# A decoder trunk's input projection: five counting rounds in four units where it was three in two, and its table four units later

## The chip, the cores and the metric

The kernel runs on one core of a Trainium2 chip. The metric is the device time of one execution in microseconds (us). A core has TensorE (PE, matrix products), VectorE (DVE), ScalarE (ACT), GpSimd (POOL) and SyncE (SP, which here issues DMAs and waits), and 16 DMA engines. Each engine runs its own list of instructions in order; they wait for each other by semaphores.

## What is computed

One inference step of a decoder trunk of two layers, for a prompt of 1024 tokens and 8 samples of 8 tokens each. Each layer normalises its rows, projects them once (`w_in`), runs three groups of heads side by side, projects their outputs and ends with a SwiGLU feed-forward part. The change touches the choice of keys for the samples' sparse attention:

```python
def sample_dsa(q, k, v, iq, ik, iw, ck, cv, cik, page_table):
    ...
    n_sel = min(TOPK_MAX, L // 4)          # 256 of 8200 keys
    ...
    sc = index_scores(iq, iw, ik_all, key_pos[None, :] <= q_pos[:, None])
    vals, idx = lax.top_k(sc, n_sel)
    ...
    return sparse_attend(q, k_sel, v_sel, jnp.isfinite(vals))

def token_mixers(h, l, pos, mstate, shift0, S0, attn_fn, p):
    ...
    proj = h @ p['w_in'][l]
```

## The kernel before

`stage_front` runs once per layer. It multiplies the normalised rows with `w_in`. The work is cut into 72 **units** (0 to 71), each one block of columns of `w_in` by one tile of 128 rows. There are eight blocks of columns: the index keys, index queries, queries, keys with values (K/V), two of the RWKV part and two of the mLSTM part. The ninth tile holds the 64 sample rows; its units are done as two halves side by side (line 491) and are shorter. From unit 36 on the blocks are: 36 to 44, 45 to 53, 54 to 62 and 63 to 71; in each the first (36, 45, 54, 63) is the sample unit. K/V units are 27 to 35. A unit is eight **slices** (`slice_of`), one per 128 rows of `w_in`. PE writes it into one of two PSUM banks, ScalarE evicts it (`evict`, lines 628 to 631), and SyncE stores it (`store_plain`). PE may begin unit u when unit u-2 is evicted. For the units up to 35 there is more: VectorE rotates them (`rotate`), PE transposes them (`turn_out`, line 534, at the end of PE's step u for unit u-2), and VectorE copies the transposes out (line 717) at the end of its own step.

Beside the projection runs the samples' search. The 8200 scores of each of 64 sample rows lie in `s`, two halves on 128 partitions. The 256th largest is found bit by bit, in 32 rounds (0 to 31). In a **round** VectorE counts half of the columns that reach the candidate (`count`, line 749) while ScalarE does the other half with a sign function (`sign`, line 645). PE adds the partitions' counts (`add_counts`, line 526). VectorE then decides on the bit and makes the next candidate (`settle` and `select`, lines 754 to 790).

The order is written out by hand. `ROUND_AT` says after how many slices PE makes each round's addition; `place_of(k)` turns that into a unit and a slice. In VectorE's step u the rounds placed in unit u come first, then the rotation of unit u-1, then the copy of unit u-2's transposes. `signs_before(u)` says which sign passes ScalarE makes ahead of the eviction of unit u. Before, three rounds lie in every two units, after slices 5, 11 and 16, from unit 33 on; round 31 is in unit 54.

After the rounds come an exact count of all columns, and the table. `EXACT` = 55 is the unit behind which PE adds up that count (line 584). `TABLES` = 56: from there VectorE makes masks and running sums (lines 797 to 818). PE adds behind unit 57 (lines 587 and 588) and behind unit `RANKED` = 64 (lines 599 and 600), and VectorE writes the final ranks into `area` (line 825). In its step `TABLED` = 66 SyncE stores two small tables of page counts and two tables of ranks, 64 x 4096 words each (line 394):

```python
                    if u == TABLED:
                        store_tables()
                all_stored(NU - 1)
                sp.wait_ge(out_stored, 64)
                sp.wait_ge(fixed, 160)
```

The last lines are near the end of SyncE's part: `all_stored` waits for every unit's store, and the next line for the tables'. The profile puts these waits at SyncE's last line, 443. A barrier of all engines ends the stage. The next stage reads the tables back (lines 1869 and 1874).

Of the kernel before, what the change touches and what calls it, by code (L numbers as in the profile page):

```python
# [18 lines left out]
KT = D // P  # L19
# [141 lines left out]
def stage_front(nc, l, io, sc, const, nT):  # L161

    first = l == 0
# [31 lines left out]
    COUNT0 = ENDED + 1  # L195
    BITS = 31
# [1 line left out]
    SHARE = N // 2  # L198
    HELD = 65535

    ROUND_AT = (5, 11, 16)

    def place_of(k):

        two, n = divmod(k, len(ROUND_AT))
        u, slice_end = divmod(KT * 2 * two + ROUND_AT[n], KT)
        return (COUNT0 + u - 1, KT) if slice_end == 0 else (COUNT0 + u, slice_end)

    rounds_at = {}
    for k_ in range(BITS + 1):  # L210
        u_, end_ = place_of(k_)
        rounds_at.setdefault(u_, []).append((end_, k_))

    def signs_before(u):

        two, second = divmod(u - COUNT0, 2)
        first = len(ROUND_AT) * two + 2 * second
        return range(first, min(first + (1 if second else 2), BITS + 1)) if u >= COUNT0 else ()

    EXACT = place_of(BITS)[0] + 1  # L220
    TABLES = EXACT + 1
    RANKED = TABLES + 8
# [13 lines left out]
    with Stage(nc) as st:  # L236
# [65 lines left out]
        with nc.Block() as block:  # L302
# [300 lines left out]
            def _(act):  # L603
# [43 lines left out]
                def step(u):  # L647
                    if first and 1 <= u < TILES - 1:
                        square(u + 1)
                    if first and 2 <= u < TILES:  # L650
                        turn_in(u)
                    for J in pieces(u)[:-1]:
                        piece(J)
                    for k in signs_before(u):
                        sign(k)
                    evict(u)
                    for J in pieces(u)[-1:]:
                        piece(J)
# [3219 lines left out]
def build(nc, io):  # L3878
# [14 lines left out]
    with ExitStack() as ctx:  # L3893
        const = {}
        for name, shape in (("ident", [P, P]), ("eps", [P, 1]), ("ones", [P, P]), ("lneps", [P, 1]),
                            ("masks", [P, NMASK, P])):
            const[name] = ctx.enter_context(nc.sbuf_tensor("c_" + name, shape, F32))
        const["lrow"] = ctx.enter_context(nc.sbuf_tensor("c_lrow", [P, 1], F32))
        const["new_bias"] = ctx.enter_context(nc.sbuf_tensor("c_new_bias", [NS, NS + 1], F32))
        const["slots"] = ctx.enter_context(nc.sbuf_tensor("c_slots", [P, NSLOT], F32))  # L3900
        stage_start(nc, io, sc, const)
        def turned_rows():
            return nc.sbuf_tensor("nT", [P, KT, ROWS], F32, allow_name_mangling=True)

        with turned_rows() as nT:
            stage_front(nc, 0, io, sc, const, nT)
        for l in range(DEPTH):
            stage_attend_mix(nc, l, io, sc, const)
            with Stage(nc) as both:
                rows = RwkvRows(both)  # L3910
                stage_samples(nc, l, io, sc, const, rows)
                stage_prompt_mix(nc, l, io, sc, const, rows)
            with turned_rows() as nT:
                stage_mix_ffn(nc, l, io, sc, const, nT)
                if l + 1 < DEPTH:
                    stage_front(nc, l + 1, io, sc, const, nT)
# [94 lines left out]
```

## Time and profile before

| | us |
|---|---|
| median of 3 runs | 5799.68 (5795.87 to 5804.31) |
| profiled execution, its own time | 5798.44 |
| its span in the trace | 5796.3 |
| PE busy | 4906.6 (85%) |
| VectorE busy | 2954.7 (51%) |
| ScalarE busy | 1518.7 (26%) |

Times in the trace count from the start of the span. The first layer's search lies at about 336 to 501 us and the second's at 3211 to 3376; the projection stages end at about 611 and 3487 us. "x20" in a timeline means twenty records of one kind in a row. A product in float32 leaves two records, so a slice of an ordinary unit is two and one of a sample unit four. In a releaser's brackets stands how long the engine was idle before the row, and who ended it.

### The profile page before, as it was taken

Reading aid. Unit: us, or ns where it says so; the run is one execution under the profiler, and the core shown is the slowest. Engines: PE = TensorE matmul, PEld = TensorE weight load, DVE = VectorE, ACT = ScalarE, POOL = GpSimd, SP = SyncE. Lnnn points to the kernel's source line nnn. Section 1 sums busy time; section 2 is a strip of 40 time slices with the busy share of each in tenths; the row PEclk is TensorE's granted clock in tenths of the full one; section 3 lists DMA queues with packets and bytes.
Section 4 is the critical chain, followed back from the end, with each engine's and each line's share of the span. In section 5 each row is a group of like instructions: output and inputs, shape, how many; then the busy total and the mean of one; then the engine's idle time right before and its main releaser. Section 6 shows DMA issues by size and latency. Waiting matters only on the chain. (4 is left out here: it accounts for less than half of the span.)

```text
span 5796.3 us, 59972 instructions
## 1 busy us (share of the span) xinstructions
PE 4906.6 (85%) x22450; PEld 3134.3 (54%) x22474; DVE 2954.7 (51%) x6746; ACT 1518.7 (26%) x2877; POOL 298.4 (5%) x328
## 2 busy tenths in 40 slices
PE   5999777586688899989989996756766988999999
PEld 3344444455565488874443444435555655888643
DVE  2255454476874377760021545545778744777400
ACT  1232123257353100000012412233673521000000
POOL 1000232000000000001000002320000000000000
PEclk9999666576699999999989995565766999999999
DMA  8732432310002311227234324332100032111221
GB/s 287 248 102 79 122 101 84 79 31 17 11 24 89 123 55 65 67 91 276 79 102 130 113 77 115 104 98 54 31 17 21 17 115 102 67 60 67 83 69 52
DMA packets 372580, 510.47 MB, mean 88 GB/s; under 512 B 69779, under 2 KB 277205, under 8 KB 363637
## 3 DMA queue, kind: packets, MB, share of 16 engines
q1 hardware_dynamic: 325188, 367.15, 20.1%
q0 software_dynamic: 29696, 134.24, 7.2%
q10 hardware_dynamic: 17408, 5.25, 0.4%
q8 instruction: 181, 2.97, 0.2%
q14 instruction: 107, 0.87, 0.0%
HBM read 367.61 MB, written 149.08 MB: 89 GB/s over the span
## 5 line engine op out<-in xcount | busy, mean ns | idle before, releaser
L493 PE MATMUL pp<-w_in,nT 128*128 128x512 f32 x1792 | 803.2, 599 | 0.0
L493 PEld LDWEIGHTS pp<-w_in,nT 128*128 128x128 f32 x1792 | 330.0, 191 | 387.2 <-issue 387.1
L3509 PE MATMUL x<-nT,wgu 128*128 128x272 f32 x2112 | 510.7, 395 | 14.7 <-DMA wgu<-in_w_gate 14.7
L3739 PE MATMUL pm<-w_down,hT 128*128 128x512 f32 x1024 | 448.3, 596 | 28.5 <-DMA hT<-scratch_hT 28.5
L3509 PEld LDWEIGHTS x<-nT,wgu 128*128 128x128 f32 x2112 | 404.5, 192 | 99.7 <-DMA wgu<-in_w_gate 15.5
L3509 PE MATMUL x<-n_sum,w_sum 128*128 128x272 f32 x1408 | 341.4, 396 | 12.6 <-DVE n_sum L3568 12.6
L3739 PEld LDWEIGHTS pm<-w_down,hT 128*128 128x128 f32 x1024 | 195.3, 191 | 272.5 <-issue 272.5
L1904 POOL DMA_INDIRECT kv_sel<-in_cache_kv,kv_idx x256 | 247.3, 966 | 1412.5 <-DVE kv_idx L2048 1175.4
L3592 DVE RECIPROCAL exp_neg<-one_more 128x544 f32<-128x544 f32 x88 | 312.7, 3553 | 3.0
L3509 PEld LDWEIGHTS x<-n_sum,w_sum 128*128 128x128 f32 x1408 | 270.2, 192 | 69.7 <-issue 13.4
L3805 DVE TENSOR_TENSOR x_tile<-pm,x_tile 128x512 f32<-128x512 f32 x32 | 22.2, 693 | 538.2 <-PE pm L3739 538.2
L1541 ACT ACTIVATE area<-score,cand 128x640 f32<-128x640 f32 (+3 forms) x256 | 250.2, 979 | 97.6 <-DVE cand L1710 92.5
L717 DVE COPY tT<-p_turn 128x512 f32<-128x512 f32 (+2 forms) x72 | 37.8, 525 | 367.0 <-PE p_turn L534 334.6
L1915 PE MATMUL bank<-page_ranks,page_of_slot 64*128 64x130 f32 x512 | 142.3, 424 | 82.5 <-DVE slot_page L2040 53.5
L2039 DVE TENSOR_SCALAR_CACHE_REDUCE seen<-bank,c_slots 128x128 f32<-128x128 f32 x256 | 89.4, 349 | 222.7 <-PE bank L1915 146.3
L3779 ACT ACTIVATE xn<-x_tile 128x1024 f32<-128x1024 f32 x18 | 19.0, 1057 | 693.1 <-DVE x_tile L3805 656.0
L631 ACT ACTIVATE proj<-pp 128x512 f32<-128x512 f32 (+1 forms) x130 | 70.8, 545 | 478.2 <-PE pp L493 440.9
L3539 ACT ACTIVATE exp_neg<-hT 128x544 f32<-128x544 f32 x88 | 57.8, 657 | 481.1 <-DVE hT L3573 290.3
L1915 PEld LDWEIGHTS bank<-page_ranks,page_of_slot 64*128 64x128 f32 x512 | 108.4, 293 | 130.6 <-issue 130.4
L3532 ACT ACTIVATE first_product<-x 128x544 f32<-128x544 f32 x44 | 27.5, 624 | 558.0 <-PE x L3509 558.0
L3739 PE MATMUL pm<-w_down_rest,hT 128*128 128x512 f32 x384 | 170.0, 592 | 0.0
L3509 PE MATMUL x<-nT,w_sum 128*128 128x272 f32 x704 | 168.5, 392 | 0.0
(716 smaller groups left out, 8526.7 us busy)
## 6 DMA issues: line engine op xcount, KB each, us to landing
scratch_pages<-page_quarters POOLq DMA_DIRECT2D x32, 1024.0 KB, 8.6
area<-scratch_pages SPq DMA_DIRECT2D x64, 512.0 KB, 5.7
w_in<-in_w_in SPq DMA_DIRECT2D x14, 2048.0 KB, 8.6
scratch_hT<-hT SPq DMA_DIRECT2D x44, 544.0 KB, 2.9
wgu<-in_w_gate SPq DMA_DIRECT2D x22, 1024.0 KB, 5.4
wgu<-in_w_up SPq DMA_DIRECT2D x22, 1024.0 KB, 5.4
hT<-scratch_hT SPq DMA_DIRECT2D x16, 1408.0 KB, 8.1
w_down<-in_w_down SPq DMA_DIRECT2D x16, 1024.0 KB, 15.4
```

What stands on the lines that cost most here:

```text
L493: ins = pe.matmul(pp[u % 2][:, 0:cw], nT[:, k, t * P:(t + 1) * P], w[:, k, 0:cw], start=(k == 0), stop=(k == KT - 1))
L631: act.activation(pr[u % PR][:, 0:cw], pp[u % 2][:, 0:cw], ACT.Copy).then_inc(chunk_out, 1)
L717: dve.tensor_copy(tT[u % 2][:, 0:n, :], ptx[:, 0:n, :]).then_inc(turned_out, 1)
L1541: act.activation(rank[:, off[i]:off[i] + width(i)], acc[:, off[i]:off[i] + width(i)], ACT.Sign, bias=cand[:, n:n + 1].bitcast(F32), scale= ...
L1904: pool.indirect_dma_start(kv[n % RING][:, f, :], None, table, bass.IndirectOffsetOnAxis(ap=k_idx[:, token(n), f:f + 1], axis=0)).then_inc( ...
L1915: ins = pe.matmul(p_found[:, f, :], pick[n // 2 % 2][halves[n % 2], f * P:(f + 1) * P], rk[halves[n % 2], n // 2, :], start=True, stop=True)
L2039: chain(dve.tensor_scalar(seen[:, :], p_found[:, f, 0:PAGE], r1_col[:, f:f + 1], 0.0, ALU.is_lt, ALU.add, accum_out=off[:, token(n), f:f + ...
L3509: ins = pe.matmul(out[:, j, :], left[:, k, :], right[:, k, j * QN:(j + 1) * QN], start=(k == 0), stop=(k == HK - 1))
L3532: act.activation(p1[:, :, :], bank(M, P1), ACT.Copy).then_inc(p1_r, 1)
L3539: act.activation(e[n % 2][:, :, :], quarter(p, q), ACT.Exp, scale=-1.0).then_inc(exped, 1)
L3592: chain(dve.reciprocal(e[b][:, :, :], sg[:, :, :]))
L3739: ins = pe.matmul(pm[b][n][:, :], h[b][:, k, :], weights(k, slice(n * 512, (n + 1) * 512)), start=(k == 0), stop=(k == FT - 1))
```

## The change

The table of places has five rounds for every four units (32 slices), after slices 6, 13, 19, 26 and 32, where it had three for two. `slices_to` is new and gives the slice of a round. The list of sign passes is now worked out from it: the pass of round k stands ahead of the eviction of the unit in which the slice behind round k-1 lies. Everything else follows from `place_of`: round 31 is in unit 58, `EXACT` is 59, `TABLES` 60, `RANKED` 68 and `TABLED` 70. In the changed file the lines from there on have numbers four higher.

```diff
@@ -198,24 +198,28 @@
-    ROUND_AT = (5, 11, 16)
+    SPAN = 4
+    ROUND_AT = (6, 13, 19, 26, 32)
+
+    def slices_to(k):
+
+        spans, n = divmod(k, len(ROUND_AT))
+        return KT * SPAN * spans + ROUND_AT[n]
 
     def place_of(k):
 
-        two, n = divmod(k, len(ROUND_AT))
-        u, slice_end = divmod(KT * 2 * two + ROUND_AT[n], KT)
+        u, slice_end = divmod(slices_to(k), KT)
         return (COUNT0 + u - 1, KT) if slice_end == 0 else (COUNT0 + u, slice_end)
 
-    rounds_at = {}
+    rounds_at, signs_at = {}, {}
     for k_ in range(BITS + 1):
         u_, end_ = place_of(k_)
         rounds_at.setdefault(u_, []).append((end_, k_))
+        signs_at.setdefault(COUNT0 + (slices_to(k_ - 1) + 1) // KT if k_ else COUNT0, []).append(k_)
 
     def signs_before(u):
 
-        two, second = divmod(u - COUNT0, 2)
-        first = len(ROUND_AT) * two + 2 * second
-        return range(first, min(first + (1 if second else 2), BITS + 1)) if u >= COUNT0 else ()
+        return signs_at.get(u, ())
```

PE, units 34, 35 and the sample unit 36, before (L526 is a round's addition, L534 the transposes; in this list a slice is one instruction, or two of the sample unit's):

```order
L493 MATMUL pp_154<-w_in_107,nT 128x512 x3
L526 MATMUL p_score<-counts,c_masks 128x2
L493 MATMUL pp_154<-w_in_107,nT 128x512 x5
L526 MATMUL p_score<-counts,c_masks 128x2
L534 MATMUL p_turn<-c_ident,proj_117 128x128 x2
L493 MATMUL pp_155<-w_in_107,nT 128x512 x5
L526 MATMUL p_score<-counts,c_masks 128x2
L493 MATMUL pp_155<-w_in_107,nT 128x512 x3
L534 MATMUL p_turn<-c_ident,proj_118 128x128 x2
L491 MATMUL pp_154<-w_in_108,nT 64x256 x6
L526 MATMUL p_score<-counts,c_masks 128x2
L491 MATMUL pp_154<-w_in_108,nT 64x256 x10
```

The same three units in the changed kernel:

```order
L497 MATMUL pp_154<-w_in_107,nT 128x512 x5
L530 MATMUL p_score<-counts,c_masks 128x2
L497 MATMUL pp_154<-w_in_107,nT 128x512 x3
L538 MATMUL p_turn<-c_ident,proj_117 128x128 x2
L497 MATMUL pp_155<-w_in_107,nT 128x512 x3
L530 MATMUL p_score<-counts,c_masks 128x2
L497 MATMUL pp_155<-w_in_107,nT 128x512 x5
L538 MATMUL p_turn<-c_ident,proj_118 128x128 x2
L495 MATMUL pp_154<-w_in_108,nT 64x256 x4
L530 MATMUL p_score<-counts,c_masks 128x2
L495 MATMUL pp_154<-w_in_108,nT 64x256 x12
```

Unit 34 has one round instead of two, after slice 5 instead of 3 and 8; unit 35 has its round after slice 3 instead of 5; unit 36 has its first after two slices instead of three, and its second at the end as before.

SyncE, the end of the stage, before:

```order
L325 DMA scratch_pa<-proj1_116 128x512
L389 DMA scratch_page_counts<-iq_all_133 64x33
L390 DMA scratch_page_counts<-iq_all_133 64x32
L394 DMA scratch_ranks<-area_125 64x4096 x2
L325 DMA scratch_pa<-proj2_117 128x512
L325 DMA scratch_pa<-proj3_118 128x512
L325 DMA scratch_pa<-proj4_119 128x512
L325 DMA scratch_pa<-proj0_115 128x512
L325 DMA scratch_pa<-proj1_116 128x512
L302 UNCONDITIONAL_BRANCH
```

And in the changed kernel:

```order
L329 DMA scratch_pa<-proj4_119 128x512
L329 DMA scratch_pa<-proj0_115 128x512
L393 DMA scratch_page_counts<-iq_all_133 64x33
L394 DMA scratch_page_counts<-iq_all_133 64x32
L398 DMA scratch_ranks<-area_125 64x4096 x2
L329 DMA scratch_pa<-proj1_116 128x512
L306 UNCONDITIONAL_BRANCH
```

Five stores of units stood behind the table's; now one does.

## Rows read from the trace of the kernel before

**Rows 1.** The page, costliest group: busy us, mean ns of one, idle before.
```profile
L493 PE MATMUL pp<-w_in,nT 128*128 128x512 f32 x1792 | 803.2, 599 | 0.0
```

**Rows 2.** Waits of PE, 335.8 to 500.9 us: us in total, times, longest.
```profile
PE p_score L526 <- DVE area L749: 5.2, 4, 2.2
```

**Rows 3.** Windows: length, busy us of PE, PEld, DVE, ACT, POOL; granted clock, DMA.
```profile
335.85:500.88 165.03, 159.81 (x493) 75.96 (x492) 109.53 (x236) 80.65 (x90) 0.00 (x0) 0.99 0.36 125
```

**Rows 4.** Timeline of PE, layer 2, units 34 to 38: start, us, what, idle before.
```profile
3218.28 2.74 PE L493 MATMUL pp<-w_in,nT 128*128 128x512 f32 x6
3221.96 0.38 PE L526 MATMUL p_score<-counts,c_masks 128*128 128x2 f32 x2 [0.94 <-DVE area L749]
...
3234.38 1.52 PE L491 MATMUL pp<-w_in,nT 128*64 128x256 f32 x12
3238.09 0.59 PE L526 MATMUL p_score<-counts,c_masks 128*128 128x2 f32 x2 [2.20 <-DVE area L749]
3238.61 3.78 PE L491 MATMUL pp<-w_in,nT 128*64 128x256 f32 x20
...
3250.13 2.74 PE L493 MATMUL pp<-w_in,nT 128*128 128x512 f32 x6
3253.94 0.38 PE L526 MATMUL p_score<-counts,c_masks 128*128 128x2 f32 x2 [1.07 <-DVE area L749]
```

**Rows 5.** Timeline of PE, layer 2, ordinary units and the sample unit 45.
```profile
3258.56 0.28 PE L526 MATMUL p_score<-counts,c_masks 128*128 128x2 f32 x2
3258.70 4.54 PE L493 MATMUL pp<-w_in,nT 128*128 128x512 f32 x10
3263.08 0.28 PE L526 MATMUL p_score<-counts,c_masks 128*128 128x2 f32 x2
3263.22 5.40 PE L493 MATMUL pp<-w_in,nT 128*128 128x512 f32 x12
...
3301.77 0.28 PE L526 MATMUL p_score<-counts,c_masks 128*128 128x2 f32 x2
3301.98 2.38 PE L491 MATMUL pp<-w_in,nT 128*64 128x256 f32 x20
3305.37 0.38 PE L526 MATMUL p_score<-counts,c_masks 128*128 128x2 f32 x2 [1.01 <-DVE area L749]
```

**Rows 6.** Timeline of DVE, layer 2, unit 34.
```profile
3218.49 0.42 DVE L717 COPY tT<-p_turn 128x256 f32<-128x256 f32 x1 [3.19 <-PE p_turn L534]
...
3221.82 0.08 DVE L749 DVE_READ_ACCUMULATOR area<-s,cand 128x1 f32 x1
```

**Rows 7.** Timeline of DVE, layer 2, the end of the table.
```profile
3435.92 0.15 DVE L821 COPY c_new_bias<-p_score 64x1 f32<-64x1 f32 x1 [17.41 <-PE p_score L600]
...
3436.34 2.35 DVE L825 TENSOR_SCALAR area<-s,limits 128x4096 f32<-128x4096 f32 x1
```

**Rows 8.** Timeline of SP's DMA issues: layer 1's end of stage, then layer 2's.
```profile
576.92 1.23 SPq L394 DMA_DIRECT2D scratch_ranks<-area  x2
582.23 27.79 SPq L325 DMA_DIRECT2D scratch_pa<-proj  x5
613.38 2.40 SPq L1874 DMA_DIRECT2D page_counts<-scratch_page_counts  x4
...
3452.02 2.30 SPq L394 DMA_DIRECT2D scratch_ranks<-area  x2
3457.33 27.79 SPq L325 DMA_DIRECT2D scratch_pa<-proj  x5
```

**Rows 9.** Line 394's four stores: first and last start; issue to landing.
```profile
L394 SPq DMA_DIRECT2D scratch_ranks<-area x4: 589/597/1662, 576.9 to 3453.7; - x4
DMA to landing us min/median/max: 7.0/9.9/11.7
```

**Rows 10.** DMA engines' busy tenths in 40 slices of 582 to 592 us.
```profile
DMA  9000097293996369988898225543220299500000
```

**Rows 11.** SP's waits, 609 to 615 us: us in total, times, longest.
```profile
SPq L443 <- DMA scratch_pa<-proj: 1.5, 1, 1.5
```

## The prediction

> **What bounds the kernel now.** I read the page first. TensorE (PE) is the engine that carries the time, and its costliest group is the input projection, line 493 [rows 1]. All of the change lies in that projection stage, which runs once per layer. There the question is which wait ends last, so I asked for the waits of PE in the search's stretch alone. In 165.03 us [rows 3] it waits 5.2 us, four times, always for VectorE's count [rows 2]; layer 2 has the same row. So at most about 10 us of the span are waits that a slower pace of rounds could remove.
>
> Next I read PE's timeline around each wait. The four are 0.94 us in unit 34, 2.20 in unit 36, 1.07 in unit 38 and 1.01 in unit 45 [rows 4, 5] (0.94 + 2.20 + 1.07 + 1.01 = 5.22). Everywhere else the round is ready in time: from round to round through ordinary units there are ten matmul records, 4.54 us, and no idle time [rows 5]. Each slice of an ordinary unit is two records, 5.40 - 4.54 = 0.86 us; of a sample unit four, 2.38 / 5 = 0.46 us [rows 5]. PE already runs at its full 2.4 GHz level through nearly all of the stretch (granted 0.99) [rows 3].
>
> The waits have two causes, and the change treats them differently. **In unit 45** the bound is the loop itself: count, total, settle, next count. It takes 3305.37 - 3301.77 = 3.60 us [rows 5], and five sample slices fill only 2.38. **In units 34, 36 and 38** it is the order on VectorE. In the K/V units VectorE ends a unit with the copy of PE's transposes (line 717), which PE makes only after its unit. The next round's count starts behind that copy: it ends at 3221.90, and PE goes on at 3221.96, 3.68 us after it began unit 34 at 3218.28 [rows 4, 6]. In unit 38 the same takes 3253.94 - 3250.13 = 3.81 us. A first round asked for after slice 3 (2.6 us) waits; after slice 5 (4.3 us) it doesn't.
>
> **The change part by part.** Number of rounds: 32 in either kernel, with the same instructions; all PE work is there as before. A round costs PE 0.23 us (3263.08 - 3258.56 = 4.52 us from count to count, where five slices take 4.3) and does so wherever it stands. That part is nothing.
>
> The pace in ordinary units: 5.33 slices per round become 6.4. No wait stood there, so nothing is gained.
>
> The K/V units, by the new table. Unit 34's round moves from slice 3 to slice 5: its wait goes, with about 0.1 us of exposed weight load (the count's record is 0.38 us instead of 0.28). Unit 35's only round moves from slice 5 to slice 3: the same wait appears there. These two cancel. Unit 38's first round moves from slice 3 to 5: -1.07 - 0.1 = -1.2 us. Unit 36 is the awkward one. It is a sample unit, and its round moves from slice 3 to slice 2. The count is ready at the same 3.7 us after the unit's start (3238.09 - 3234.38) [rows 4], so one slice, 0.46 us, moves from before the wait to behind it. The wait grows to 2.66 us and the unit becomes 0.46 us longer. The trace has something more there: after the wait of 2.20 us the 20 records take 3.78 us, where unit 45 takes 2.38, and the count's record 0.59 instead of 0.38 [rows 4, 5]: PE has fallen to the 1.2 GHz level and has come back before the unit ends. The four records that are added behind the wait cost 0.46 us at full clock and up to 0.84 at half. I take 0.46, since the 20 records already outlast the slow part.
>
> Unit 45: six sample slices instead of five stand before its round: -0.46 us. In unit 54 the gap is 2 ordinary and 5 sample slices, 4.0 us, over 3.60: still no wait. Sum per layer: -1.2 + 0.46 - 0.46 = -1.2 us, **-2.4 us for both** (from -1.5, with unit 36 all at half clock, to -3).
>
> ScalarE: its evictions of units 34, 35 and 37 stand behind a sign pass that waits for the next unit's candidate, as that of unit 33 does before. They end about 4 us into the next unit, and PE needs them only at the unit after (6.9 us). Cover enough. VectorE's exact count and the table's passes (lines 777 to 818) move by four units with the PE steps that they serve, at the same distances: seven units, one of them a sample unit, from line 587 to line 599 in either kernel. VectorE idles 17.41 us there [rows 7]. Nothing.
>
> **The table's store is where the price is.** It is issued in SyncE's step 70 instead of 66. The stage has 72 units (0 to 71), so only one unit's store follows it. Its data is ready in time (line 825 ends at 3438.7, three units ahead of the issue) [rows 7]. The issue stands just behind the store of unit 66; the next unit's store follows at 582.23 and 3457.33, 5.3 us later [rows 8]. In the changed kernel that next store is the last of the stage, so each time read relative to it can be carried over. The two table stores of 1 MB land 7.0 to 11.7 us after their issue [rows 9]. The second one of layer 1, issued at 577.5, lands at 589.2, and bytes flow until 589.5 (in quarter microseconds from 582, the pause at the thirty-first digit; what follows it is unit 68's store) [rows 10]. That is 7.3 us after the next unit's store. In layer 2 it is issued at 3453.7 and lands at 3465.4, 8.1 us after. Today the last unit's store is issued at 582.23 + 27.79 - 0.32 = 609.7, and SyncE is done 1.5 us after 610.02, so 1.8 us behind the issue; 1.9 us of barriers follow until 613.38 [rows 8, 11]. The end of the stage moves from 1.8 to 7.3 us after that issue in layer 1 and to 8.1 in layer 2: 5.5 + 6.3 = **+11.8 us**. No work covers it: all engines stand in the barrier, and the next stage reads this table. From one side, if both stores landed in the 7.0 us of the first, it would be 0.5 us per layer, about +1; from the other, if the last unit's store moved only behind the table, 1.8 us more each, about +15.5. I take the middle because it is the reading of the same three stores in the same order. Below nothing it cannot go, since SyncE waits for these stores in either case.
>
> The Trainium skill ("DMA: Bandwidth & Descriptors", section "Anatomy of one DMA — SWDGE (gpsimd) path") fits a DMA's time as 2.0 us plus the bytes at 436 GB/s, for transfers issued on the other path. By that estimate both stores together would be done in 6.8 us, and the sum would be near the lower bound instead. This trace does not agree: the second lands after 11.6 us.
>
> **Sum.** The profiled execution: 5798.4 - 2.4 + 11.8 = 5807.8 us. It lies 1.2 us under the median of the runs (5799.7), so 5809.0 as a median: +9.4 us, +0.16%. A measurement of this kernel tells about 0.2% (11.6 us) from no change, so this is just inside it.
>
> **The rivals.**
> (a) *The last store queues behind the table.* Place: the end of the stage, on the DMA engines. Price: +15.5 - 2.4 = 13.1 us, 5812.8, slower by 0.23%. It decides once the end moves by over 14 us for both layers. Against it: in layer 1 all three stores' bytes are through by 589.5. For it: layer 2's stores land later.
> (b) *PE's clock.* The longer wait in unit 36 leaves PE at 1.2 GHz into unit 37. Six ordinary slices at half speed are 5 us per layer: 5819. For it: the fall is in rows 4 already. Against: it is over within 20 records there.
> (c) *The tail is short.* Both stores land in about 7 us: -2.4 + 1 gives 5798.3, no change.
> (d) *The waits all go,* unit 36's too with its slow clock (4.1 us more than its plain length), and the tail costs nothing: -7.8 us per layer, 5784, faster by 0.27%. Against it stands the table of rounds itself: units 35 and 36 still ask too early.
> That the change doesn't do what it says: it does spread the rounds, but at the units that wait it mostly moves them; this is in the forecast.
>
> **How the numbers follow.** Forecast 0.65, (a) 0.18, (b) 0.07, (c) 0.07, (d) 0.03. The forecast's own spread, 5804 to 5813, crosses the bound of 5811.3; I give a tenth of all to that side. Slower by over 0.2%: 0.18 x 0.8 + 0.07 + part of the forecast = 0.28; faster 0.03; within 0.2%: 0.69. The range runs from (c) to between (a) and (b): 5798 to 5816.
>
> **What would show it.** In the new profile the search stretch has waits of about 0.9 us in unit 35, 2.7 in unit 36 and 0.55 in unit 45, none in 34 and 38; PE's stretch from unit 33 to the last unit's end is 1.2 us shorter. Between the last unit's store and the next stage's first DMA there are 9 to 10 us instead of 3.7, ended by the table's store. If that gap is 4 to 5 us, the tail is wrong; if over 11, (a) is right; if unit 37 is over 8 us, (b).

## The result and the profile after

The changed kernel takes 5808.26 us (median of 22 runs, 5798.89 to 5814.75), the kernel before 5799.65 us (22 runs, 5793.56 to 5810.62). The ratio is 1.0014, with a 95% interval of 1.0008 to 1.002: slower by 8.6 us. The interval excludes 1, so the loss is real, and it is under the 0.2% that the prediction called no change. The median lies 0.7 us from the predicted 5809.0. The interval alone is some 7 us wide (4.6 to 11.6 us), so that closeness is partly luck.

The waits of TensorE (PE) in the first layer's search, as in [rows 2]; layer 2 has the same row. In the changed file the lines are four higher.

```profile
PE p_score L530 <- DVE area L753: 4.3, 3, 2.6
```

The timeline of PE in layer 2, units 34 to 37 and, in the last two rows, unit 45; the counterpart of [rows 4, 5]:

```profile
3230.61 4.46 PE L497 MATMUL pp<-w_in,nT 128*128 128x512 f32 x10
3234.90 0.28 PE L530 MATMUL p_score<-counts,c_masks 128*128 128x2 f32 x2
...
3237.92 2.74 PE L497 MATMUL pp<-w_in,nT 128*128 128x512 f32 x6
3241.73 0.38 PE L530 MATMUL p_score<-counts,c_masks 128*128 128x2 f32 x2 [1.07 <-DVE area L753]
...
3246.66 1.08 PE L495 MATMUL pp<-w_in,nT 128*64 128x256 f32 x8
3250.37 0.38 PE L530 MATMUL p_score<-counts,c_masks 128*128 128x2 f32 x2 [2.63 <-DVE area L753]
3250.69 4.50 PE L495 MATMUL pp<-w_in,nT 128*64 128x256 f32 x24
...
3255.61 5.32 PE L497 MATMUL pp<-w_in,nT 128*128 128x512 f32 x12
...
3312.99 2.81 PE L495 MATMUL pp<-w_in,nT 128*64 128x256 f32 x24
3316.37 0.38 PE L530 MATMUL p_score<-counts,c_masks 128*128 128x2 f32 x2 [0.57 <-DVE area L753]
```

Unit 34 has no wait any more, unit 35 has one of 1.07 us, unit 36 one of 2.63, unit 45 one of 0.57; the one in unit 38 is gone. Behind the long one the 24 records of unit 36 take 4.50 us; in unit 45 the same 24 take 2.81. The window of one microsecond in the middle of them has a granted clock of 0.50, which is the 1.2 GHz level (columns as in [rows 3]):

```profile
3252.00:3253.00 1.00, 1.00 (x8) 0.51 (x6) 1.00 (x1) 1.00 (x1) 0.00 (x0) 0.50 0.83 227
```

From 3255 us on, which is before unit 37, it is 1.00 again. Four waits of 5.2 us have become three of 4.3.

The end of the stage on SyncE's queue, layer 1 and layer 2, the counterpart of [rows 8]:

```profile
609.66 1.24 SPq L398 DMA_DIRECT2D scratch_ranks<-area  x2
614.97 0.33 SPq L329 DMA_DIRECT2D scratch_pa<-proj  x1
624.34 2.39 SPq L1878 DMA_DIRECT2D page_counts<-scratch_page_counts  x4
...
3490.72 1.23 SPq L398 DMA_DIRECT2D scratch_ranks<-area  x2
3496.04 0.33 SPq L329 DMA_DIRECT2D scratch_pa<-proj  x1
3505.37 2.39 SPq L1878 DMA_DIRECT2D page_counts<-scratch_page_counts  x4
```

And SyncE's waits between 614 and 626 us (us in total, times, longest), where [rows 11] had one of 1.5 us for the unit's store:

```profile
SPq L444 <- DMA scratch_ranks<-area: 6.7, 1, 6.7
SPq L447 <- DMA scratch_pa<-proj: 0.5, 1, 0.5
```

The long wait at the end of the stage is now the one for the rank tables. Behind it the last unit's own store costs another 0.5 us.

Two stretches hold the whole change, and I read them in every kernel below. The **stretch** runs from the start of the pair of transpose records at the end of PE's step 32 to the issue of the last unit's store; the **gap** from there to the next stage's first DMA.

| layer 1 / layer 2, us | stretch | gap |
|---|---|---|
| before | 274.13 / 274.10 | 3.68 / 3.64 |
| changed | 272.98 / 273.02 | 9.37 / 9.33 |
| difference | -1.15 / -1.08 | +5.69 / +5.69 |

Together 9.2 us, where the medians show 8.6. The profiled execution of the changed kernel is a long one (5814.75 us) and lies 16.3 us over that of before. The other 7.1 us are in work that the change does not touch: 6.4 ahead of unit 33 in layer 1 (step 32's transposes at 341.99 us instead of 335.57), 1.4 between the stages and -0.6 behind the second. Single executions scatter by 16 us, so I explain the medians by the two stretches and not by the spans.

### The profile page after: what moved, and what is told of

Same layout as the page of the kernel before. It is cut to its first block and busy times, and to the rows that moved or that the text cites. A ratio compares the mean times of both kernels' runs of the same rounds, so it can differ in the third digit from the quotient of the medians.

```text
span 5812.6 us, 59972 instructions
## 1 busy us (share of the span) xinstructions
PE 4919.7 (85%) x22450; PEld 3140.7 (54%) x22474; DVE 2955.6 (51%) x6746; ACT 1517.6 (26%) x2877; POOL 298.6 (5%) x328
## 5 line engine op out<-in xcount | busy, mean ns | idle before, releaser
L649 ACT ACTIVATE area<-s,cand 128x2080 f32<-128x2080 f32 x64 | 129.8, 2028 | 151.7 <-DVE cand L794 149.8
```

What stands on the lines that cost most here:

```text
L649: act.activation(hit[:, N - SHARE:N], s[:, N - SHARE:N], ACT.Sign, bias=cand[:, 0:1].bitcast(F32), scale=-1.0, accum_out=cnt[:, k, 1:2]).t ...
```

## The experiments

Ten kernels ran on the chip in three sets, each set beside runs of the kernel before on the same chip. That kernel's median was 5784.8, 5787.0 and 5801.0 us in the three sets, so I give ratios to it, and read small differences from the stretch and the gap. The theory: the change gains some 2 us by moved waits and pays some 11 for the table's store behind the last unit. The rivals: the time comes from PE's clock behind unit 36; the store's place costs little; the waits in the K/V units are the loop's own.

### The store one step earlier

```diff
-    TABLED = RANKED + 2
+    TABLED = RANKED + 1
```

> The changed kernel, with the table's store in SyncE's step 69 instead of 70, so that two units' stores follow it. Nothing is left out. Theory (the store's tail behind the last unit is what the change costs): the tables are issued 6.9 us earlier, the second lands about 0.6 us after the last unit's store is issued, under the 1.8 us that this store needs for itself. The gap from the last unit's store to the next stage's first DMA goes from 9.35 us back to 3.7 in both layers, and the time is that of the changed kernel minus 11.3 us: about 2.3 us under the kernel before, 5797.4. Rival (the longer time comes from elsewhere, for instance from PE's clock behind unit 36): the gap falls but the time stays within 3 us of 5808.

Measured: 0.9991 of the kernel before (0.9981 to 1.0001). SyncE's queue, layer 1:

```profile
593.29 1.23 SPq L398 DMA_DIRECT2D scratch_ranks<-area  x2
598.60 7.19 SPq L329 DMA_DIRECT2D scratch_pa<-proj  x2
609.13 2.40 SPq L1878 DMA_DIRECT2D page_counts<-scratch_page_counts  x4
```

The last store is issued at 598.60 + 7.19 - 0.33 = 605.46; the gap is 3.67 us, in layer 2 3.65. The stretch stays at 272.96. One unit more of cover takes the whole cost away. The three waits on the count are there as in the changed kernel (4.3 us, longest 2.6), so the rival, PE's clock behind unit 36, doesn't carry the loss.

### The store alone, in the kernel before

```diff
-    TABLED = RANKED + 2
+    TABLED = RANKED + 6
```

> The kernel before with three rounds in two units; only the table's store moves from SyncE's step 66 to 70. Nothing is left out. Theory: the gap grows from 3.7 to about 9.4 us in both layers, the four waits on the count stay as before (5.2 us per layer), and the time is 11.3 us over the kernel before: 5811, some 2.3 us over the changed kernel. Rival (the place of the store costs little once the tables have been ready for four units): gap under 5 us, time within 3 us of 5799.7.

Measured: 1.0021 (1.001 to 1.0032), 12 us by the ratio where 11.3 were expected. The gaps are 9.36 and 9.33 us, the stretch 274.04 and 274.12 as before, and the waits are the old ones:

```profile
PE p_score L526 <- DVE area L749: 5.2, 4, 2.2
```

So the cost is the store's place and nothing of the rounds; the rival of a low price falls.

### The store one step later

```diff
-    TABLED = RANKED + 2
+    TABLED = RANKED + 3
```

> The changed kernel with the table's store one step later still, in step 71, so that it stands behind the last unit's store. Nothing is left out. Theory (the end of the stage follows the table's landing one for one): the first rank store is issued 1.5 us behind the last unit's store instead of 5.3 ahead of it, the second lands 12.2 us after that, and with 1.9 us of barriers the gap is 15.6 us instead of 9.35, in both layers; 12.5 us over the changed kernel. Rival (the tail is partly the contention with the last unit's store, whose 256 KB go between the table's): with nothing beside it the second store lands about 1.2 us sooner, and the gap is 14.4.

Measured: 1.0033 (1.0022 to 1.0044); layer 1's queue:

```profile
610.04 0.51 SPq L393 DMA_DIRECT2D scratch_page_counts<-iq_all  x1
610.60 0.60 SPq L394 DMA_DIRECT2D scratch_page_counts<-iq_all  x1
611.24 1.23 SPq L398 DMA_DIRECT2D scratch_ranks<-area  x2
624.60 2.39 SPq L1878 DMA_DIRECT2D page_counts<-scratch_page_counts  x4
```

The last unit's store is at 609.68, so the gap is 14.92 us (14.88 in layer 2), between the two expectations. From the first rank store's issue to the next stage it is 13.36 us, in the changed kernel 624.34 - 609.66 = 14.68. The second store lands 10.9 us after its issue instead of 11.7. So the last unit's store, when it goes between, holds the table up by 0.8 us of landing. In the end of the stage it is 1.3; the other 0.5 us is the wait for that store itself. That share of contention was in the reading that the prediction carried over.

### The transposes first

```diff
                         pe.wait_ge(iq_r, 1)
+                    if COUNT0 <= u < NTURN + 2:
+                        turn_out(u - 2)
                     unit(u)
...
-                    if 2 <= u < NTURN + 2:
+                    if 2 <= u < COUNT0:
                         turn_out(u - 2)
```

> The changed kernel; from unit 33 on PE makes the transposes of unit u-2 ahead of unit u's slices instead of behind them. Nothing is left out. Theory (in the K/V units the first round waits because VectorE's copy of the transposes, at the end of its step, waits for PE to end its unit): the waits in units 35 (1.07 us) and 36 (2.63 us) go, with the half-speed stretch behind the second; in unit 36 about 0.6 us are left before the second round, since six sample slices are shorter than the loop of 3.6 us, and unit 45 keeps its 0.57. The stretch from unit 33 to the last unit's store is about 4.9 us shorter per layer, the time 9.8 us under the changed kernel: 5798.5. Rival (the loop of count, total and settling itself bounds the K/V units): the waits stay at about 1 and 2.6 us and the time within 3 us of 5808.

Measured: 1.0012 (1.0 to 1.0023). The changed kernel was at 1.0014 and the rival expected no change from it; a stretch shorter by what the profile shows below would give about 1.0002. The interval holds both, so the time alone doesn't tell them apart, and the profile decides. PE's timeline, layer 2, units 35 to 37:

```profile
3232.41 2.74 PE L497 MATMUL pp<-w_in,nT 128*128 128x512 f32 x6
3234.99 0.28 PE L530 MATMUL p_score<-counts,c_masks 128*128 128x2 f32 x2
...
3239.81 1.08 PE L495 MATMUL pp<-w_in,nT 128*64 128x256 f32 x8
3240.83 0.38 PE L530 MATMUL p_score<-counts,c_masks 128*128 128x2 f32 x2
3241.14 2.81 PE L495 MATMUL pp<-w_in,nT 128*64 128x256 f32 x24
3244.53 0.38 PE L530 MATMUL p_score<-counts,c_masks 128*128 128x2 f32 x2 [0.58 <-DVE area L755]
3245.69 0.41 PE L538 MATMUL p_turn<-c_ident,proj 128*128 128x128 f32 x2 [0.78 <-DVE tT L723]
```

The waits of 1.07 and 2.63 us are gone, and with the second the slow stretch: the 24 records take 2.81 us. So it was VectorE's copy behind the transposes that made the first round of these units late, and not the loop, which shows only in the 0.58. New are two waits of PE in front of a pair of transposes, 0.61 us at unit 33 and 0.78 at unit 37; I had not expected them. The row names what they wait for: line 723, VectorE's copy of the pair before, which must be out of PSUM first. At unit 37 that copy stands behind a count and a rotation on VectorE. The next expectation calls these waits "for the rotation"; the last to end is the copy. The stretch is 269.65 us, 3.3 shorter than in the changed kernel, where I had said 4.9; the two new waits are 1.4 of the missing 1.6.

### The same in the kernel before

The edit is the same, in the other file.

> The kernel before (three rounds in two units, the table in step 66); only PE's transposes of unit u-2 go ahead of unit u's slices from unit 33 on. Nothing is left out. Theory (the waits in units 34, 36 and 38 are those for VectorE's copy behind the transposes): the waits of 0.94 and 1.07 us go, in unit 36 about 1.0 us is left (five sample slices against the loop), unit 45 keeps its 1.01, and some 1.4 us of new waits for the rotation appear at units 33 and 37. The stretch from unit 33 to the last unit's store is 3.9 us shorter per layer, the time 7.8 us under the kernel before, a ratio of 0.9987. Rival (the loop bounds these units): waits and time as before.

Measured: 0.9986 (0.9977 to 0.9995). But the stretch is 272.26 us in both layers, only 1.9 shorter than before, where 3.9 were expected. PE's timeline, layer 2:

```profile
3219.32 0.38 PE L526 MATMUL p_score<-counts,c_masks 128*128 128x2 f32 x2 [1.01 <-DVE area L751]
3220.49 0.41 PE L534 MATMUL p_turn<-c_ident,proj 128*128 128x128 f32 x2 [0.78 <-DVE tT L719]
3220.74 6.15 PE L493 MATMUL pp<-w_in,nT 128*128 128x512 f32 x10
```

The waits are as expected in size: 1.01 us is left in unit 36, and the new ones are those of the last experiment, again for the copy (here line 719). What I had left out is the clock. Two waits stand 0.4 us apart here, and the ten records behind them take 6.15 us instead of 4.46. The windows say the same; columns are length, busy time of PE, PE's weight loads, VectorE, ScalarE and GpSimd, PE's granted clock as a share of full, DMA share and GB/s:

```profile
3220.70:3227.00 6.30, 6.30 (x15) 2.80 (x14) 3.04 (x5) 2.12 (x2) 0.00 (x0) 0.73 0.86 289
```

0.73 in the mean is a part of the window at 1.2 GHz and the rest at 2.4. That is 1.7 us lost, most of the missing 2. It is the mechanism of rival (b), in another kernel: the idle time is followed by a stretch at the lower clock, which costs more than the 0.78 us of the wait just before it.

### Both edits

The transposes first in the changed kernel, and the table's store in step 69.

> The changed kernel with both edits: the transposes first, and the table's store in step 69. Nothing is left out. The theory adds the parts: the gap is 3.7 us as in the kernel before (-11.3 against the changed kernel), the stretch from unit 33 is 3.3 us per layer shorter than the changed kernel's (-6.7), together 8.9 us under the kernel before, a ratio of 0.9985. Rival (the parts do not add, since a shorter search only moves work to a later wait): above 0.9993.

Measured: 0.9981 (0.9972 to 0.999), the fastest by the profile: stretch 269.65 us in both layers, gap 3.67 and 3.66. By the two stretches it is 8.9 us under the kernel before, a ratio of 0.9985. The parts add, and the version beats both kernels. Against the kernel before with the transposes first (0.9986, 0.9977 to 0.9995) the intervals overlap. By the profile it is 2.6 us per layer shorter than that one, and 1.7 of them are the slow stretch that it doesn't have.

### What sets the table's landing

Three edits of the two rank stores themselves. First, one store of 128 partitions for two of 64:

```diff
-                    for f in range(2):
-                        sp.dma_start(ranks[f], eq[f * NS:(f + 1) * NS, 0:HALF]).then_inc(out_stored, 16)
+                    sp.dma_start(ranks, eq[:, 0:HALF]).then_inc(out_stored, 16)
...
-                sp.wait_ge(out_stored, 64)
+                sp.wait_ge(out_stored, 48)
```

> The changed kernel, with the two rank stores of 64 partitions and 1 MB each issued as one store of 128 partitions and 2 MB, in the same step 70. Nothing is left out. Theory one (each store of 64 partitions keeps only half of the path out of SBUF busy, so that two behind one another take 11.7 us at some 210 GB/s): the one store lands 7 to 8 us after its issue, the gap shrinks from 9.35 to about 5 to 5.5 us, and the time is about 8 us under the changed kernel: 5800. Theory two (the rate is set by the number of bytes, whatever the partitions): it lands after 11 to 12 us, gap over 8.5 us, time within 3 us of 5808.

Measured: 1.0131 (1.0115 to 1.0146). Neither theory had this. Layer 1's queue, and the DMA engines' busy tenths and rate from 606 to 656 us in slices of 1.25:

```profile
608.43 0.57 SPq L397 DMA_DIRECT2D scratch_ranks<-area  x1
613.73 0.33 SPq L329 DMA_DIRECT2D scratch_pa<-proj  x1
652.15 2.40 SPq L1877 DMA_DIRECT2D page_counts<-scratch_page_counts  x4
```

```profile
DMA  0511012521111111111111111111111111000067
GB/s 0 214 35 52 26 52 93 188 59 52 52 52 52 52 52 52 52 52 52 52 52 52 52 52 52 52 52 79 52 52 52 52 52 52 39 13 0 5 165 218
```

The gap is 38.4 us, and for 30 us about a tenth of the DMA engines' time is busy, at 52 GB/s. The new store's destination has an outermost dimension of two (2 x 64 x 4096). The Trainium skill ("DMA: Bandwidth & Descriptors", section "Why a DMA increments its semaphore by 16 and not by 1") says that a transfer is spread over at most 16 engines, and over no more than the outermost dimension allows. The trace agrees. From 616 to 646 us, when little but this store was running, its queue shows (packets, MB, share of 16 engines):

```profile
q1 hardware_dynamic: 104, 1.61, 12.9%
```

12.9% of 16 is 2.1 engines. No run changed the shape alone, so the cause is read from this row and the rule, and not tested. I had not looked at the shape, and the run says nothing on the two theories.

Then the second store on ScalarE's queue:

```diff
-                    for f in range(2):
-                        sp.dma_start(ranks[f], eq[f * NS:(f + 1) * NS, 0:HALF]).then_inc(out_stored, 16)
+                    sp.dma_start(ranks[0], eq[0:NS, 0:HALF]).then_inc(out_stored, 16)
...
+                    if u == TABLED:
+                        ranks = sc["ranks"].rearrange("(q f g) k -> f q (g k)", f=2, g=NPAGES // 2)
+                        act.wait_ge(table_r, 1)
+                        act.dma_start(ranks[1], eq[NS:2 * NS, 0:HALF]).then_inc(out_stored, 16)
```

> The changed kernel; of the two rank stores the first (partitions 0 to 63) stays with SyncE in step 70, the second (partitions 64 to 127) is issued by ScalarE behind its eviction of unit 70. Nothing is left out. Theory one (a store of 64 partitions uses half of the path out of SBUF, and two on one queue run one behind the other): side by side they land after 7 to 8 us both, and the gap shrinks from 9.35 to about 5 us, 8.5 us less in all. Theory two (210 GB/s is what 16 engines give for these rows of 16 KB, in whatever order): both land at about 11.5 us and the gap stays between 8.5 and 9.5.

Measured: 1.001 (1.0 to 1.002), gaps 8.22 and 8.47 us. It is inconclusive: ScalarE's store was issued at 604.10 and SyncE's only at 608.42. SyncE had unit 70's store and the page counts ahead of it, and its second issue of page counts took 2.66 us instead of 0.60. So I put the rank store ahead of the page counts, and ran the same order on one queue as a control.

> The changed kernel; in step 70 SyncE issues the rank store of partitions 0 to 63 first, ahead of the page counts, and ScalarE issues that of partitions 64 to 127 at the same time, so that the two really run side by side. Nothing is left out. Theory one (64 partitions keep half of the path out of SBUF busy): both land about 7.5 us after their issue, about the time at which the last unit's store needs itself, and the gap from that store to the next stage is 4 to 5.5 us. Theory two (about 200 GB/s is all that the 16 engines give for these rows): both land after 11 to 12 us, gap over 8 us.

> The control for the last one: the changed kernel with the rank stores ahead of the page counts, both still on SyncE's queue. Nothing is left out. The rank stores are issued 1.1 us earlier; the page counts come behind them and are small. The gap is 9.35 - 1.1 = 8.3 us, or up to 9.3 if the page counts queue behind the ranks and end last.

Measured: 1.0003 (0.9992 to 1.0013) with two queues, 1.0012 (1.0002 to 1.0021) with one. The issues of the first, window 600 to 615 us, with the time to landing at the end of the row:

```profile
scratch_ranks<-area ACTq DMA_DIRECT2D x1, 1024.0 KB, 7.3
scratch_ranks<-area SPq DMA_DIRECT2D x1, 1024.0 KB, 11.4
```

They were issued within 1 us of each other, and still one lands after 7.3 us and the other after 11.4, as on one queue. The two queues' packets say why: between 602.4 and 608 us ScalarE's queue (q10) moved its whole store, and SyncE's (q1) a single packet; between 608 and 615 it is the other way round.

```profile
q10 hardware_dynamic: 64, 1.05, 96.1%
q1 hardware_dynamic: 1, 0.00, 0.1%
```

```profile
q1 hardware_dynamic: 416, 1.46, 85.2%
q10 hardware_dynamic: 16, 0.00, 0.1%
```

Layer 2 is the same: ScalarE's last large packets end by 3486 us, and SyncE's begin behind them. So the stores did not run side by side, though they were issued so. The last unit's store is issued late in these two kernels, so I count from unit 70's store to the next stage: 15.15 and 14.43 us with two queues, 15.09 and 15.07 with one, 16.24 and 16.20 in the changed kernel. The order gives the 1.1 us that were expected; the second queue gives nothing in layer 1 and 0.6 us in layer 2. What ends the stage is another store here: in both kernels SyncE's wait is for the page counts, which now come behind the ranks (two queues, layer 1):

```profile
SPq L443 <- DMA scratch_page_counts<-iq_all: 3.6, 1, 3.6
```

The hope that a second queue makes both land after 7.5 us falls. Theory one itself, that a store of 64 partitions uses half of the path out of SBUF, is not decided: the stores went one behind the other, and the single store of 128 partitions ran on two engines. What sets the rate stays open: in the changed kernel the second store lands 5.3 us after the first (11.7 - 7.0, issued 0.6 later), 1.05 MB at some 200 GB/s from 16 engines or 12 each, while the two engines of the single store moved 26 each.

## Why the prediction was right, point by point

| term | predicted, us | measured, us |
|---|---|---|
| waits of units 34 and 35 | cancel | 0.94 goes, 1.07 comes |
| unit 36 | wait 2.66, +0.46 | wait 2.63, 8.44 to 8.95: +0.51 |
| unit 38 | wait of 1.07 goes | gone |
| unit 45 | wait 0.55 | 0.57 |
| stretch, both layers | -2.4 | -2.2 |
| end of stage, layer 1 | +5.5 | +5.69 |
| end of stage, layer 2 | +6.3 | +5.69 |
| sum | +9.4 | +9.2 by the stretches, +8.6 by the medians |

**The waits.** The reading of two causes held: the edit that moves the transposes takes away the waits of units 35 and 36 and leaves the loop's. Most of what the slower pace removed came back in the next unit, because the new table asks for the first round after slice 3 in unit 35 and after slice 2 in unit 36.

**The end of the stage.** The step that carried most of the sum was to read the landing of the same three stores, in the same order, from the place where they were hidden. Moving the store alone shows it both ways (9.36 us with the old rounds, 3.67 with the new). The term for layer 2 was 0.6 us too large: I had carried over one long issue (1.66 us for the first rank store, in [rows 9] the maximum), which does not recur at the new place; there all four issues take 0.59 to 0.61 us. The time given to layer 1 was the better model for both. Its 7.3 us, though, are the end of all three stores' bytes; the table itself was read to land 7.0 us after the next store's issue (589.2 - 582.2). In the changed kernel it lands at 7.0 as well, and the last unit's store makes it 7.5. So the size was right, with part of it under another name.

**The rivals.** (a), the last store behind the table, would have given gaps of over 11 us. The store does land last, but only 0.5 us behind the tables, where (a) asked for 1.8. (b): PE's clock does fall in unit 36, but the unit's records outlast it and unit 37 runs at full speed (twelve records, 5.32 us). The mechanism itself is real, as the kernel before with transposes first shows. (c), the short tail, falls, and so does the estimate from the Trainium skill that stood beside it: the second store lands after 11.7 us here too. (d): units 35 and 36 do ask too early. That the change moves the rounds but takes little off the waits was in the forecast.

**Chances.** 0.14% is within 0.2%, the likeliest case at 0.69.

## What to carry to other kernels

When a schedule is stretched, look at what hangs from its end: a result that was stored with five units of cover and now has one can cost more than all the waits that the stretching removes, and moving that store one step earlier pays it back. To price such a tail, take the landing times from the place where the same transfers are hidden now, in their order and with their neighbours, and not from a rate. And before a round is moved away from a wait, ask who releases it: here it was a copy at the end of another engine's step, and the wait came back wherever the first round of such a unit was asked for within its first three slices.

## What the runs showed of the hardware

- Joining two stores of 1 MB into one of 2 MB made the landing about 30 us later, at 52 GB/s on two of 16 engines (12.9% busy). The new store's destination has an outermost dimension of two; no run changed that alone.
- Two queues did not make two stores of 1 MB land sooner than one queue: 7.3 and 11.4 us against 7.0 and 11.7. One queue moved its whole 1.05 MB before the other's store began, in both layers.
- PE's granted clock fell to the 1.2 GHz level (0.50) after a wait of 2.20 and one of 2.63 us, and also behind two of 1.01 and 0.78 us that stood 0.4 us apart: ten records behind them took 6.15 us instead of 4.46. A single wait of 1.07 us left it at 1.00, and so did a pair of 0.58 and 0.78 us in the changed kernel with the transposes first.
- SyncE's issue of a small store of page counts took 2.3 to 4.9 us behind a rank store on its own queue. With a rank store issued on ScalarE's queue 1.6 to 1.7 us earlier it took 2.6 to 2.7 us. Ahead of the rank stores on one queue it took 0.5 to 0.6 us.
